# Expert weights in pairs of units: rows of 16 KB instead of 8 KB in a two-layer diffusion backbone

## The diff under test

Expert loads come in groups of one or two units. The first two rounds over 16 slots stay single units; after them neighbouring slots are filled by one transfer of two units, whose row in each partition is 16 KB; the last expert goes in single units again. The host packs the two units of a pair row by row, so that a pair is one contiguous piece of 2 MB. A pair counts on the `filled` semaphore of its first slot; `used` stays one for each slot. To let slots lie side by side, some buffers of the expert stage move in the arena (`YS[1]`, `H2`, `G2`, `WK`, `SN`, `XG[1]`, three of the extra slots), and one extra slot waits for one more event.

```diff
 def placed(extra):
...
+    def put(layer, units, slots):
+        loads[slots[0]] += 1
+        for unit, slot in zip(units, slots):
+            place[layer, unit] = slot, slots[0], loads[slots[0]]
+        order.append((layer, units, slots, [uses[slot] for slot in slots]))
...
-        ring = sorted(range(SLOTS), key=lambda i: last.get(i, i - SLOTS))
+        ring = sorted(range(SLOTS), key=lambda i: (min(last.get(i & ~1, i - SLOTS), last.get(i | 1, i - SLOTS)), i))
...
-        turn = [8, 9, 10] + at[0:2] + [15, 11] + at[2:4] + [12, 13] + at[4:8] + [14]
         alone = ahead.pop(0)
-        for n, (of, unit) in enumerate(ahead + [(layer, ("expert", n)) for n in range(ALL_EXP)]):
-            put(of, unit, turn[n % 16])
+        experts = [("expert", n) for n in range(ALL_EXP)]
+        singly = [8, 9, 10] + at[0:2] + [15, 11] + at[2:4] + [12, 13] + at[4:8] + [14]
+        for n, slot in enumerate(2 * singly):
+            of, unit = ahead.pop(0) if ahead else (layer, experts.pop(0))
+            put(of, [unit], [slot])
             if n == 2:
-                put(*alone, 16)
+                put(alone[0], [alone[1]], [16])
+        pairs = [sorted(at[n:n + 2]) for n in range(0, 8, 2)]
+        turn = [[9, 10], pairs[0], [11], pairs[1], [12], [13, 8], pairs[2], pairs[3], [15, 14]]
+        n = 0
+        while experts:
+            slots = turn[n % len(turn)]
+            n += 1
+            for part in [slots] if len(experts) > 12 else [[slot] for slot in slots[:len(experts)]]:
+                put(layer, [experts.pop(0) for _ in part], part)
...
 def packed_experts(w):
...
+    for layer, group, _, _ in placed(EXTRAS)[1]:
+        if group and group[0][0] == "expert":
+            n, m = group[0][1], len(group)
+            out[layer, n:n + m] = units[layer, n:n + m].transpose(1, 0, 2).reshape(m, P * SLOT)
...
-        EXTRA = [at(17888, SLOT), at(19936, SLOT), at(25600, SLOT), at(30976, SLOT),
-                 at(6144, SLOT), at(15840, SLOT), at(3072, SLOT), at(0, SLOT), at(21984, SLOT)]
-        H2 = at(2048, KC, P)
+        EXTRA = [17888, 19936, 21984, 30976, 6144, 15840, 3072, 1024, 24032]
+        H2 = at(0, KC, P)
...
-            ready = {8: jobs_done, 9: jobs_done, 10: jobs_done, 11: [(rows_out, 32)], 12: merged, 13: merged,
+            ready = {8: jobs_done, 9: jobs_done, 10: jobs_done + [(sqd_mm, 1)], 11: [(rows_out, 32)], 12: merged, 13: merged,
...
-                if use:
-                    sp.wait_ge(used[i].s, use)
+                for i, use in zip(group, taken):
+                    if use:
+                        sp.wait_ge(used[i].s, use)
...
-                    sp.dma_start(slots[i], w_exp[l, unit[1]]).then_inc(filled[i].s, 16)
+                    c0, c1 = unit[1] * P * SLOT, (unit[1] + len(units)) * P * SLOT
+                    sp.dma_start(span(group), a["w_exp"][l, c0:c1].rearrange("(p n) -> p n", p=P))\
+                        .then_inc(filled[i].s, 16)
...
-                pe.wait_ge(filled[i].s, 16 * (use + 1))
+                i, first, load = place[l, unit]
+                pe.wait_ge(filled[first].s, 16 * load)
```

More of the change, by code:

```diff
@@ L39 @@
 SLOT = 2048
+EXTRAS = 9
 ATT_UNITS = 64
@@ L194, in placed @@
 def placed(extra):
[L196 to L202, removed]
+    place, order, uses, loads, last = {}, [], [0] * (SLOTS + extra), [0] * (SLOTS + extra), {}
+    def put(layer, units, slots):
[3 more added lines that the diff above has]
+        order.append((layer, units, slots, [uses[slot] for slot in slots]))
+        for slot in slots:
+            uses[slot] += 1
+            last[slot] = len(order)
     for layer in range(DEPTH):
-        ring = sorted(range(SLOTS), key=lambda i: last.get(i, i - SLOTS))
+        ring = sorted(range(SLOTS), key=lambda i: (min(last.get(i & ~1, i - SLOTS), last.get(i | 1, i - SLOTS)), i))
         body = [u for u in PLAN if u[0] != "gain2" and (layer == 0 or u[:2] != ("ada", 0))]
         for n, unit in enumerate(body):
-            put(layer, unit, ring[n % SLOTS])
+            put(layer, [unit], [ring[n % SLOTS]])
         at = [place[layer, u][0] for u in body[-8:]]
@@ L212, in placed @@
             ahead += [(layer + 1, ("ada", 0, k)) for k in range(KC)]
-        turn = [8, 9, 10] + at[0:2] + [15, 11] + at[2:4] + [12, 13] + at[4:8] + [14]
         alone = ahead.pop(0)
-        for n, (of, unit) in enumerate(ahead + [(layer, ("expert", n)) for n in range(ALL_EXP)]):
-            put(of, unit, turn[n % 16])
-            if n == 2:
-                put(*alone, 16)
+        experts = [("expert", n) for n in range(ALL_EXP)]
[3 more added lines that the diff above has]
+            put(of, [unit], [slot])
+            if n == 2:
+                put(alone[0], [alone[1]], [16])
+        pairs = [sorted(at[n:n + 2]) for n in range(0, 8, 2)]
+        assert all(b == a + 1 for a, b in pairs)
+        turn = [[9, 10], pairs[0], [11], pairs[1], [12], [13, 8], pairs[2], pairs[3], [15, 14]]
[5 more added lines that the diff above has]
+                put(layer, [experts.pop(0) for _ in part], part)
         order.append((layer, None, None, None))
@@ L274, in packed_experts @@
     parts = [w[n].reshape(DEPTH, NE, 4, 2, P, D).transpose(0, 1, 2, 4, 3, 5) for n in ("w_gate", "w_up", "w_down")]
-    out = np.stack(parts, 2)
-    return np.ascontiguousarray(out).reshape(DEPTH, NE, EXP_UNITS * P, SLOT)
+    units = np.stack(parts, 2).reshape(DEPTH, ALL_EXP, P, SLOT)
+    out = np.zeros((DEPTH, ALL_EXP, P * SLOT), np.float32)
+    for layer, group, _, _ in placed(EXTRAS)[1]:
+        if group and group[0][0] == "expert":
+            n, m = group[0][1], len(group)
+            out[layer, n:n + m] = units[layer, n:n + m].transpose(1, 0, 2).reshape(m, P * SLOT)
+    return out.reshape(DEPTH, ALL_EXP * P * SLOT)
 VECS = {"norms": 0, "small": 768, "cached": 1156, "keyval": 2724, "bias": 4772}
@@ L366, in backbone @@
         CTX_DV = at(27136, 512)
-        YS = [at(5120, D), at(2048, D)]
+        YS = [at(5120, D), at(0, D)]
         AC = at(14816, BF)
@@ L373, in backbone @@
         AFT = at(8576, TOK)[0:NE]
[L374 to L377, removed]
+        G2 = at(24032, 2, D)
+        WK = at(26080, TOK)[0:NE]
+        SN = at(26464, TOK)[0:NE]
+        XG = [at(12768, KC * GE * CAP + XW - CAP), at(26080, KC * GE * CAP + XW - CAP)]
         AFF = at(30720, NT, NE)
@@ L432, in sem, with span @@
             return Signal(ctx.enter_context(nc.semaphore(name)), per, base)
-        slots = [ring[:, i] for i in range(SLOTS)] + EXTRA
+        slots = [ring[:, i] for i in range(SLOTS)] + [at(c, SLOT) for c in EXTRA]
+        assert len(EXTRA) == EXTRAS
         filled = [sem(f"filled{i}") for i in range(len(slots))]
         used = [sem(f"used{i}") for i in range(len(slots))]
-        place, order = placed(len(EXTRA))
+        place, order = placed(EXTRAS)
+        def span(group):
+            if len(group) == 1:
+                return slots[group[0]]
+            if group[0] < SLOTS:
+                return ring[:, group[0]:group[0] + 2].rearrange("p s n -> p (s n)")
+            first, second = (EXTRA[i - SLOTS] for i in group)
+            assert second == first + SLOT
+            return at(first, 2 * SLOT)
         def held(g, e, c):
@@ L527, in _ @@
             w_att = a["w_att"].rearrange("l (u p) n -> l u p n", p=P)
-            w_exp = a["w_exp"].rearrange("l e (u p) n -> l (e u) p n", p=P)
             jobs_done = [(user_act, evacuated(USER_AT["pv", NJ - 1])), (user_dve, evacuated(USER_AT["br1", KC - 1]))]
             merged = [(user_dve, evacuated(USER_AT["br2", KC - 1]))]
-            ready = {8: jobs_done, 9: jobs_done, 10: jobs_done, 11: [(rows_out, 32)], 12: merged, 13: merged,
+            ready = {8: jobs_done, 9: jobs_done, 10: jobs_done + [(sqd_mm, 1)], 11: [(rows_out, 32)], 12: merged, 13: merged,
                      14: [(user_mm, USER_AT["out", 0, 1] + 1)], 15: [(user_mm, USER_AT["gate2", KC - 1] + 1)],
@@ L534, in _ @@
             l, waiting = 0, dict(ready)
-            for of, unit, i, use in order:
-                if unit is None:
+            for of, units, group, taken in order:
+                if units is None:
                     l, waiting = l + 1, dict(ready)
                     continue
+                unit = units[0]
                 if unit == ("ada", 0, 2) and l == 0 and of == 0:
@@ L545, in _ @@
                     sp.dma_start(X[:, 1:3], a["x_sample"].rearrange("b (t p) d -> p (b t) d", p=P)).then_inc(x_in.s, 16)
-                if use:
-                    sp.wait_ge(used[i].s, use)
[L549 to L552, removed]
+                for i, use in zip(group, taken):
+                    if use:
+                        sp.wait_ge(used[i].s, use)
+                    if i in waiting:
+                        apart(sp)
+                        for signal, count in waiting.pop(i):
+                            sp.wait_ge(signal.s, signal.at(l, count))
+                i = group[0]
                 if unit[0] == "expert":
```

(8 more changed lines are left out.)

## What the kernel has to compute

```python
def expert_choice_ffn(h, p):
    ...
    cap = CAPACITY_FACTOR * n // N_EXPERTS
    aff = jax.nn.softmax((xs @ p['w_router']).astype(jnp.float32), axis=-1)
    gate, idx = lax.top_k(aff.T, cap)
    xe = xs[idx]
    hg = jnp.einsum('ecd,edf->ecf', xe, p['w_gate'])
    hu = jnp.einsum('ecd,edf->ecf', xe, p['w_up'])
    ye = jnp.einsum('ecf,efd->ecd', jax.nn.silu(hg) * hu, p['w_down']) * gate[..., None].astype(h.dtype)
    out = jnp.zeros_like(xs).at[idx.reshape(-1)].add(ye.reshape(-1, d))

def trunk_layer(x, cond, p, lam_init, pos, ctx):
    ...
    x = x + gate1 * y
    h = rmsnorm(x, p['norm2']) * (1.0 + scale2) + shift2
    x = x + gate2 * expert_choice_ffn(h, p)
```

## Baseline

| | before |
|---|---|
| time, median of 3 | 1965.76 us (1965.21 to 1966.06) |
| the profiled execution's own time | 1963.23 us |
| its span | 1961.4 us |
| TensorE matmul busy | 1793.3 us (91%) |
| VectorE, ScalarE, GpSimd busy | 546.2, 324.3, 108.5 us |
| DMA packets | 78182, 542.70 MB |
| expert loads into the ring | 192 of 1024 KB, 26.3 us from issue to landing |
| expert loads into the arena | 192 of 1024 KB, 26.3 us from issue to landing |
| SyncE waited for slots of expert matmuls (line 1895) | 195.8 us in 100 waits |

### One profiled run, no edit

The page is one execution under the profiler, slowest core; times in us unless marked ns, Lnnn a source line. Parts: engine busy times, 40 slices in busy tenths (PEclk is TensorE's granted clock), DMA queues, the critical chain, the costliest instruction groups (busy, mean ns, idle before and its releaser), DMA issues.

```text
span 1961.4 us, 19088 instructions
## 1 busy us (share of the span) xinstructions
PE 1793.3 (91%) x7788; PEld 867.4 (44%) x7788; DVE 546.2 (28%) x1151; ACT 324.3 (17%) x801; POOL 108.5 (6%) x175
## 2 busy tenths in 40 slices
PE   6999999999998988878799999999998989898876
PEld 3555555655533332322255555566554333332222
DVE  1233224433412212221122341343334222121212
ACT  2232122220310000100032321222112101000001
POOL 0221030000000000000002400300000000000000
PEclk9999999999999999999999999999998999999999
DMA  9236222153699999999961462313527999999997
GB/s 385 75 150 252 92 110 76 65 214 150 274 423 424 423 423 423 423 424 423 424 247 52 175 257 86 118 46 126 216 106 299 423 423 424 423 423 423 424 423 299
DMA packets 78182, 542.70 MB, mean 277 GB/s; under 512 B 9160, under 2 KB 9608, under 8 KB 16400
## 3 DMA queue, kind: packets, MB, share of 16 engines
q1 hardware_dynamic: 76528, 535.65, 67.0%
q0 software_dynamic: 1568, 5.84, 0.8%
HBM read 538.24 MB, written 3.21 MB: 276 GB/s over the span
## 4 chain that ended last, share of the span: by engine, by line
PE 64%; SPq 26%; DMA 4%; DVE 3%; issue 2%; ACT 1%; DVEq 0%; ACTq 0%
SPq L554 25%; PE banks L1895 13%; PE banks L1533 13%; PE banks L1517 12%; PE banks L1554 6%; PE banks L1806 4%; PE banks L1412 4%; DMA arena<-in_w_exp 3%; PE banks L1965 2%; PE banks L1701 1%; PE banks L1648 1%; PE banks L1464 1%; PE banks L1759 1%; PE banks L1872 1%; DMA ring<-in_w_att 1%
## 5 line engine op out<-in xcount | busy, mean ns | idle before, releaser
L1895 PE MATMUL banks<-ring,arena 128*64 128x512 f32 x1536 | 350.3, 597 | 37.4 <-DMA ring<-in_w_exp 21.1
L1895 PE MATMUL banks<-arena 128*64 128x512 f32 x1536 | 350.5, 596 | 29.1 <-DMA arena<-in_w_exp 23.2
L1533 PE MATMUL banks<-arena,ring 128*128 128x384 f32 x768 | 252.7, 487 | 0.0
L1517 PE MATMUL banks<-ring,arena 128*128 128x384 f32 (+1 forms) x768 | 244.1, 479 | 1.8 <-ACT arena L721 1.8
L1895 PEld LDWEIGHTS banks<-arena 128*64 128x64 f32 x1536 | 104.9, 137 | 260.4 <-issue 179.3
L1895 PEld LDWEIGHTS banks<-ring,arena 128*64 128x64 f32 x1536 | 103.8, 136 | 261.5 <-issue 179.9
L1533 PEld LDWEIGHTS banks<-arena,ring 128*128 128x128 f32 x768 | 145.1, 190 | 98.9 <-issue 1.5
L1517 PEld LDWEIGHTS banks<-ring,arena 128*128 128x128 f32 x768 | 145.8, 191 | 95.6 <-issue 2.9
L1350 DVE TENSOR_TENSOR arena<-banks,arena 32x512 f32<-32x512 f32 (+1 forms) x128 | 87.9, 687 | 275.9 <-PE banks L1895 274.6
L1412 PE MATMUL banks<-arena 128*128 128x128 f32 (+3 forms) x740 | 106.9, 278 | 43.8 <-DVE arena L1335 18.6
L1554 PE MATMUL banks<-arena,ring 128*128 128x384 f32 x384 | 129.4, 489 | 2.2 <-ACT arena L778 2.0
(11 more groups left out here) (187 smaller groups left out, 1206.0 us busy)
## 6 DMA issues: line engine op xcount, KB each, us to landing
ring<-in_w_exp SPq DMA_DIRECT2D x192, 1024.0 KB, 26.3
arena<-in_w_exp SPq DMA_DIRECT2D x192, 1024.0 KB, 26.3
ring<-in_w_att SPq DMA_DIRECT2D x80, 1024.0 KB, 7.1
ring<-in_w_att SPq DMA_DIRECT2D x26, 768.0 KB, 8.6
arena<-in_w_att SPq DMA_DIRECT2D x12, 1024.0 KB, 8.8
ring<-in_w_att SPq DMA_DIRECT2D x8, 672.0 KB, 22.3
arena<-gate_rows POOLq DMA_DIRECT2D x4, 1024.0 KB, 6.4
arena<-in_w_vec SPq DMA_DIRECT2D x2, 1024.0 KB, 14.7
```

The source lines that it names most:

```text
L1517: ins = pe.matmul(ps[:, 0:width], hT[:, k, P * t:P * t + P], slots[n][:, c0:c0 + width], start=k == 0, stop=k == KC - 1)
L1533: ins = pe.matmul(ps[:, 0:TOK], w[:, k, P * (c % 2):P * (c % 2) + P], hT[:, k], start=k == 0, stop=k == KC - 1)
L1895: ins = pe.matmul(PS[64 * h:64 * h + 64, bank], lhs(k), slots[i][:, c0:c0 + BF], start=k == 0, stop=k == KC - 1)
```

## Measured

The edit hardly moved the run time (-0.27%).

The changed kernel takes 1959.66 us (median of 7 runs, 1956.94 to 1960.70), beside 1965.21 us for the kernel before (7 runs, 1962.41 to 1966.06): a ratio of 0.9973 with a 95% interval of 0.9963 to 0.9984, 5.5 us less. The profiled execution took 1960.56 us.

The account below looks back on a forecast made before the run. The prediction took the DMA engines to bound both expert stages. Longer rows were to gain 9.4 us, all on the path, with nothing charged for waits or moved buffers: 1957 us, 8 in 10 between 1949 and 1966.5.

Parts of the forecast that it names:

- What paces the kernel: In both expert stages the DMA engines set the pace, always busy at 423 GB/s; TensorE lets layer 1 gain at most 16 us.
- The main cause, the row length: In both expert stages, no byte less is moved; most rows of 8 KB become 16 KB, sparing about 9 ns a packet.
- Its size: Expert loads: rows of 16 KB run at 429 GB/s, 1.4% more; about 270 of 384 units in pairs gain 9.4 us.
- The queue should not empty: Expert loads: they land 26.3 us after issue, some ten units deep, so a pair's delay of 2.5 us should not empty it.
- the strongest way to the other side: Expert stages: pairs leave too few free slots, the queue runs dry at each group, 8 us lost, 1974 us; slower had 0.12.
- The moved buffers cost nothing that the rows show: Expert-stage buffers moved in the arena: no cost visible in the profile before the change, so nothing was set against the gain.

## Looking back

### Why the prediction was right, and where its terms were off

**What paces the kernel: right.** The prediction read that the DMA engines set the pace in both expert stages. But for the hollow below, they are busy all the time there before and after the change, from 600 to 960 us and from 1600 to 1900 us, while TensorE does 81 to 92 of 100 us, and a rate 1% higher made the stage of layer 0 4.4 us shorter (457.27 to 452.86 us). In layer 1 the chain of waits runs through TensorE's own matmuls at first, to about 1720 us before and 1677 us after, and only then through the loads.

**The main cause, the row length: right in kind.** The changed kernel took 1959.66 us against 1965.21. With all of the change but rows of 8 KB instead of 16 KB, transfers of 2 MB included, it took 1966.37 us, and with single units in the new places 1966.50. So all of the gain is the length of the row, and the moved buffers and the fewer transfers bring none. In the other direction, rows of 4 KB in the kernel before made it 1987.84 us at 413 GB/s.

**Its size: the rate of 16 KB rows was right, the part that the row length has in it was taken too large.** The prediction drew a line through short packets (4,560 bytes on average, 176 ns) and rows of 8 KB (310 ns), got 9 ns for each packet, and from it 429 GB/s, 1.4% over the 423 of before, and 9.4 us. The stretch from 700 to 960 us ran at 428.0 GB/s, and about one unit in eight there still has rows of 8 KB. From 1 / 428.0 = (1/8) / 424.1 + (7/8) / x, with 424.1 GB/s for rows of 8 KB in the changed order, rows of 16 KB have 428.6; two more executions with rows of 16 KB give 428.8 and 428.9 in the same way. 428.8 is 611.3 ns a row, a cost of 2 x 309.1 - 611.3 = 6.9 ns a row and 1.1% of the rate. 272 units x 2.47 us x 0.011 = 7.4 us, and the two stages show 7.33. Counted from the 423.2 GB/s of the kernel before, 428.8 is 1.3% more, near the 1.4% forecast; but 0.2% of that came with the new places even at rows of 8 KB, and not with the row. The point of short packets came from a mixed stretch of 16 us. Two sizes of the same load, 4 and 8 KB in the kernel before, gave 7.5 ns.

The Trainium skill, "DMA: Bandwidth & Descriptors", section "Where 436 GB/s comes from", has a ceiling of 435.2 GB/s. This case agrees: from 4 to 8 KB, 4,096 bytes more take 151.1 ns, and from 8 to 16 KB, 8,192 bytes more take 302.2 ns, both 27.1 bytes a ns, 434 GB/s on 16 engines. The section "Why small descriptors are slow (HBM only)" of the same page has a fixed cost of about 3 cycles for each packet, 3.5 ns at the 850 MHz of that page by my estimate, and holds that putting neighbouring descriptors into one packet is worth it only at 256 bytes or less. Here the cost of a row, with all that comes with it, is 6.9 to 7.5 ns, and rows, and with them packets, of 16 KB instead of 8 KB were worth 7 us of 1965; the measurement decides.

**The queue should not empty: this step failed, in one place.** The prediction held a queue of 26.3 us against a delay of 2.5 us. That is the depth in the steady state. In the first 100 us of layer 1's experts the loads are issued only as TensorE frees the slots, and they landed 17 to 20 us after their issue in pairs and 10 to 11 us in single units (medians of 1500 to 1600 us). Where TensorE stood in its gap between two experts and the first pairs waited, the rate fell to 361 GB/s from 1540 to 1560 us. 20 x (429 - 361) / 429 = 3.2 us of the DMA engines' time is lost, in a stage in which they have no other pause from 1520 us to its last loads, and the combines of its first two groups stood 110.5 us apart instead of 109.3. With two more rounds of single units in layer 1 the hollow is gone and the stage is 2.4 us shorter (442.56 against 444.92), though 28 units then have rows of 8 KB again. With single units throughout, but the changed order of slots, half of the hollow stays (388 GB/s), so not all of it is due to pairs; that the order of the slots makes the other half is argued and not shown. The prediction had this mechanism as the strongest way to the other side, at every group and 8 us; it came once, in one layer.

**"The moved buffers cost nothing that the rows show": this step missed the turn of the layers.** By the new count of slots the last expert unit of layer 0 lies in slot 0, for which the first attention unit of layer 1 waits, and SyncE issues in order. It waited 27.6 us, the DMA engines stood nearly idle toward the end of that wait (104 GB/s from 980 to 990 us, 420 before), and the turn took 20.28 us instead of 18.94. With this one unit in another slot it took 18.93.

**The sum.** The rows bring 7.3 us, the hollow takes about 3, the turn 1.3. That leaves 3 us by these parts. Taken straight from the profiles before and after, the two stages are 5.6 us shorter (457.27 to 452.86 and 446.12 to 444.92) and the turn is 1.3 us longer, 4.3 us in all. What lies between is the rate: in the profiled executions rows of 8 KB ran at 424.0 to 424.1 GB/s in both kernels with the new places and at 423.2 before, 0.2% or up to 2 us in the two stages, for which no run has a cause. Measured are 5.5 us by the medians, by the interval of the ratio 3 to 7 us, so 4.3 us agrees with it. By the medians the kernel with pairs and rows of 8 KB stood 1.5 us over before (1964.83 to 1966.37), not the 4.3 us of hollow and turn; the 2 us of the rate explain most of that, and the rest is not settled. Single runs of one kernel differ by 2 to 6 us; drops of the granted clock, in the attention stretch and just ahead of layer 1's experts, where TensorE sets the pace, were 1.7 and 1.6 us of that in the two places that were followed.

The forecast was 1957 us and 1959.66 were measured. The way to the gain was the one forecast, but its size was about 2 us too large for the row alone, and two losses of 3 and 1.3 us had been put at nothing.

### What to carry to other kernels

Where loads set the pace and the DMA engines are always busy, the length of the contiguous row still counts, at 8 KB too: work the fixed cost out from two row lengths of the same load, and only for the units that really get longer rows. Coarser loads need no more slots where the queue is deep. They emptied it here where the consumer had just begun, so keep single units until the queue has filled; keeping to one order of the slots across the switch may help too, which was not tried by itself. When the count of units changes, look which slot the last one falls into, and who waits for it on the queue that issues in order.

### What the runs showed of the hardware

- A row cost 6.9 to 7.5 ns on one DMA engine beside its bytes: 158.6, 309.1 to 309.7 and 611.3 ns for 4, 8 and 16 KB from HBM to SBUF. One transfer of 2 MB with rows of 8 KB was no faster than two of 1 MB (424.1 and 424.0 GB/s).
- How deep the queue stands depends on the rows, and not on the slots alone: expert loads of 1 MB landed 26.3 us after their issue with rows of 8 KB and 18.4 us with rows of 4 KB, with the same 16 slots. No run here looked into the limit behind it.
- With the arrivals in pairs TensorE pauses less often and longer (194 waits for expert loads, 176.4 us of idle time before them, with its weight loads counted in; 105 waits and 126.8 us after). The granted clock, 1.00 from 640 to 960 us before, was 0.97 there (0.98 in the three other kernels with pairs, 0.99 with single units in the new places). A lower clock cost nothing that shows where the loads set the pace: with the last unit of layer 0 in another slot it was 0.91 from 1800 to 1900 us against 0.98 after the change, and the stages of layer 1 took 444.88 and 444.92 us.
